# Early row loads of a decoder trunk: spread over the first layer's pieces, two of them made small

**Profile.** The page is one execution under the profiler, slowest core; times in us unless marked ns, Lnnn a source line. Parts: engine busy times, 40 slices in busy tenths (PEclk is TensorE's granted clock), DMA queues, the critical chain, the costliest instruction groups (busy, mean ns, idle before and its releaser), DMA issues.

```text
span 1249.8 us, 17085 instructions
## 1 busy us (share of the span) xinstructions
PE 1211.9 (97%) x5342; PEld 851.1 (68%) x5342; DVE 1084.5 (87%) x1321; ACT 839.5 (67%) x1096; POOL 50.0 (4%) x69
## 2 busy tenths in 40 slices
PE   6999999999989999999999999999999999999997
PEld 2445667888867776776776776776776776776764
DVE  4577898888889878998998998998998998998997
ACT  3125554444465758787777777777777777777875
POOL 0102100000000102000000000000000000000000
PEclk9999999999999999999999999999999999999999
DMA  9998858898859357999999999999999999999980
GB/s 351 351 388 308 257 176 305 294 326 301 325 196 323 135 185 295 384 383 362 386 386 349 385 387 349 384 387 350 384 388 350 383 389 350 384 389 348 399 303 34
DMA packets 196238, 409.59 MB, mean 328 GB/s; under 512 B 6708, under 2 KB 45628, under 8 KB 195940
## 3 DMA queue, kind: packets, MB, share of 16 engines
q1 hardware_dynamic: 192100, 393.82, 86.4%
q0 software_dynamic: 4096, 15.25, 3.7%
HBM read 401.70 MB, written 7.34 MB: 327 GB/s over the span
## 4 chain that ended last, share of the span: by engine, by line
PE 80%; DVE 10%; DMA 3%; ACT 2%; issue 2%; SPq 2%; DVEq 0%; ACTq 0%
PE bank L2047 22%; PE bank L2048 21%; PE bank L2049 21%; PE bank L2220 3%; DVE ada_acc L1400 3%; PE bank L2054 3%; DVE w_lo L1348 3%; PE bank L2058 2%; PE bank L2055 2%; DMA raw<-in_w_ada 2%; SPq L678 1%; DVE more_lo L1348 1%; DMA raw<-in_w_in 1%; PE bank L2554 1%; ACT w_hi L860 1%
## 5 line engine op out<-in xcount | busy, mean ns | idle before, releaser
L1348 DVE TENSOR_TENSOR w_lo<-raw,w_hi 128x1024 fp32r<-128x1024 f32 x366 | 440.9, 1226 | 51.4 <-ACT w_hi L860 49.7
L860 ACT ACTIVATE w_hi<-raw 128x1024 fp32r<-128x1024 f32 x366 | 383.3, 1058 | 130.1 <-PE bank L2049 114.6
L1348 DVE TENSOR_TENSOR more_lo<-raw,more_hi 128x1024 fp32r<-128x1024 f32 x264 | 315.0, 1219 | 12.9 <-ACT more_hi L860 12.2
L860 ACT ACTIVATE more_hi<-raw 128x1024 fp32r<-128x1024 f32 x264 | 276.4, 1061 | 58.9 <-PE bank L2049 58.9
L2047 PE MATMUL bank<-w_hi,hgT_hi 128*96 128x512 f32 x352 | 140.2, 398 | 0.3 <-DVE w_lo L1348 0.3
L2048 PE MATMUL bank<-w_hi,hgT_lo 128*96 128x512 f32 x352 | 139.1, 395 | 0.0
L2049 PE MATMUL bank<-w_lo,hgT_hi 128*96 128x512 f32 x352 | 138.0, 392 | 0.0
L2047 PE MATMUL bank<-more_hi,hgT_hi 128*96 128x512 f32 x320 | 127.2, 397 | 1.2 <-DVE more_lo L1348 1.2
L2048 PE MATMUL bank<-more_hi,hgT_lo 128*96 128x512 f32 x320 | 126.3, 395 | 0.0
L2049 PE MATMUL bank<-more_lo,hgT_hi 128*96 128x512 f32 x320 | 125.4, 392 | 0.0
L1400 DVE SCALAR_TENSOR_TENSOR ada_acc<-raw,silu_c,ada_acc 128x512 f32<-128x512 f32 x152 | 114.7, 755 | 11.8 <-DMA raw<-in_w_ada 4.4
(11 more groups left out here) (340 smaller groups left out, 1749.0 us busy)
## 6 DMA issues: line engine op xcount, KB each, us to landing
raw<-in_moe_w_gate SPq DMA_DIRECT2D x88, 1024.0 KB, 8.7
raw<-in_moe_w_up SPq DMA_DIRECT2D x88, 1024.0 KB, 9.0
raw<-in_moe_w_down SPq DMA_DIRECT2D x88, 1024.0 KB, 9.8
raw<-in_w_ada SPq DMA_DIRECT2D x48, 1024.0 KB, 11.2
raw<-in_w_in SPq DMA_DIRECT2D x20, 1024.0 KB, 11.6
raw<-in_ffn_w_gate SPq DMA_DIRECT2D x11, 1024.0 KB, 5.5
raw<-in_ffn_w_up SPq DMA_DIRECT2D x11, 1024.0 KB, 8.2
raw<-in_ffn_w_down SPq DMA_DIRECT2D x11, 1024.0 KB, 11.0
```

What stands on the lines that cost most here:

```text
L860: act.activation(like(hi_of(s)), src, ACT.Copy).then_inc(hi_done, 1)
L1348: dve.tensor_tensor(like(lo_of(s)), src, like(hi_of(s).bitcast(F32)), ALU.subtract).then_inc(split_done, 1)
```

**Timings so far.**

| what | value |
|---|---|
| median of 3 runs | 1253.24 us (1252.88 to 1253.35) |
| profiled execution, its own time | 1251.67 us |
| its span | 1249.8 us |
| PE, DVE, ACT busy | 97%, 87%, 67% of the span |
| DMA over the span | 409.59 MB, mean 328 GB/s |
| DMA, 32 to 45 us | 387 GB/s, busy share 1.05 |
| DMA, 55 to 65 us | 285 GB/s, busy share 1.05 |
| VectorE busy, 55 to 65 us | 0.50 of 10 us |
| PE busy, 76 to 120 us | 44.00 of 44 us |
| DVE busy, 150 to 190 us | 37.94 of 40 us |
| gain loads to landing, 0 to 120 us | 7.2 / 8.1 / 10.8 us (min / median / max) |

**Computes.**

```
mod = silu(c) @ w_ada[l] + b_ada[l]                  # sh1, sc1, g1, sh2, sc2, g2
h = rmsnorm(x, norm1_g[l]) * (1 + sc1) + sh1
z = h @ w_in[l]                                      # 1024 x 2560: u_a, v_a, q, k, v
# A: causal gate; ws is the lower triangle of gmlp_ws[l], 8 groups of 128 x 128
out_a = gelu(u_a) * (ws @ (rms(gelu(v_a)) * gmlp_vnorm_g[l]) + gmlp_bs[l].T)
# B: 4 heads of two softmax maps
lam = exp(sum(lam_q1[l]*lam_k1[l])) - exp(sum(lam_q2[l]*lam_k2[l])) + lam_init
out_b = rms((p0 - lam * p1) @ v) * diff_subln_g[l] * (1 - lam_init)
x = x + g1 * (concat(out_a, out_b) @ w_out[l])
# then rmsnorm(x, norm2_g[l]), a dense SwiGLU (layer 0) or top-2-of-8 experts (layer 1)
```

**Patch.** The first norm gain is loaded as two rows of 512 values and the gate bias as 16 rows of 128 values, for both layers, at the start and through GpSimd's queue. TensorE turns the bias and spreads the gain over 128 partitions, into PSUM, behind its first w_ada sum; ScalarE copies the three results to SBUF ahead of the row squares. GpSimd's order in the first layer becomes gmlp_ws, vgain, gain, lambda rows, subln. The lambda rows lie elsewhere in SBUF, their dots move from piece 8 to piece 10, and the scaling of subln, with a semaphore of its own, from the mixer rows (piece 8, in the second layer 7) to piece 11.

```diff
...
         at_ada = at[0]
         ada_bias = sb("ada_bias", [P, 2, CB])
         ada_acc = sb("ada_acc", [P, 2, CB])
+        at_sum = at[0]
         sum_hi = sb("sum_hi", [P, CB], F32R)
         sum_lo = sb("sum_lo", [P, 2, CB], F32R, offset=at_ada + 2 * CB * 4)
         at_rows = at[0]
...
         hstat = sb("hstat", [P, 2, 16])
         vgain = sb("vgain", [P, GW], offset=at_ws + NG * P * 2)
         hT = sb("hT", [P, KT, SEQ], offset=base)
-        lam_rows = sb("lam_rows", [P, 4, DEPTH, DH], offset=base + 2 * KT * SEQ * 4 + NT * INW * 4)
+        lam_rows = sb("lam_rows", [P, 4, DEPTH, DH], offset=at_sum)
         raw_ones = sb("raw_ones", [P, P], offset=base + P * 4)
         raw_future = sb("raw_future", [P, P], offset=base + 2 * P * 4)
         raw_ident = sb("raw_ident", [P, P], offset=base + 3 * P * 4)
         c_rows = sb("c_rows", [KT, P], offset=base + 4 * P * 4)
-        bsT = sb("bsT", [P, NG])
+        bs_rows = sb("bs_rows", [DEPTH * NG, P], offset=base + 5 * P * 4)
+        gain_rows = sb("gain_rows", [2, CB], offset=base + 6 * P * 4)
+        bsT = sb("bsT", [P, DEPTH * NG])
 
         qT = sb("qT", [P, NH, SEQ], offset=at_mod + SH1 * D * 4)
         kT = sb("kT", [P, NH, SEQ], offset=at_mod + SC1 * D * 4)
...
         sp_turn = sem("sp_turn")
         first_in = sem("first_in")
         x_in = sem("x_in")
-        gain0_in = sem("gain0_in")
+        small_in = sem("small_in")
+        small_mm = sem("small_mm")
+        small_out = sem("small_out")
         gain_in = sem("gain_in")
         gain_used = sem("gain_used")
         rows_in = sem("rows_in")
...
         consts = sem("consts")
         pool_step = sem("pool_step")
         mixer_in = sem("mixer_in")
+        subln_in = sem("subln_in")
         vgain_in = sem("vgain_in")
         lam_in = sem("lam_in")
         route_in = sem("route_in")
...
                     sp.dma_start(b_rows[0:DEPTH * MOD_BLOCKS, :], t["b_ada"].rearrange("l (j n) -> (l j) n", n=CB))\
                       .then_inc(rows_in, 16)
                 if n == 1:
-                    sp.dma_start(gain[:, :], t["norm1_g"][0].partition_broadcast(P)).then_inc(gain0_in, 16)
                     sp.dma_start(x[:, :, :], t["x"][0].rearrange("(a p) d -> p a d", p=P)).then_inc(x_in, 16)
 
             def load_expert(e, turn):
...
             def load_mixer(layer):
 
                 pool.dma_start(ws_raw[:, :, :], t["gmlp_ws"][layer].rearrange("g a b -> a g b")).then_inc(mixer_in, 16)
-                pool.dma_start(bsT[:, :], t["gmlp_bs"][layer].rearrange("g a -> a g"), allow_slow_non_contiguous=True)\
-                    .then_inc(mixer_in, 16)
-                broadcast(subln[:, :], t["diff_subln_g"][layer], mixer_in)
+
+            def load_subln(layer):
+
+                broadcast(subln[:, :], t["diff_subln_g"][layer], subln_in)
 
             def load_vgain(layer):
 
...
                     va = z[:, a, GW:2 * GW]
                     pool.tensor_tensor(va, va, vgain[:, :], ALU.mult).then_inc(v_step2, 1)
 
+            pool.dma_start(bs_rows[:, :], t["gmlp_bs"].rearrange("l g a -> (l g) a")).then_inc(small_in, 16)
+            pool.dma_start(gain_rows[:, :], t["norm1_g"][0].rearrange("(r n) -> r n", n=CB)).then_inc(small_in, 16)
             pool.wait_ge(consts, 4)
             pool.wait_ge(in0_used, 2)
             load_mixer(0)
+            load_vgain(0)
+            load_gain(1)
             for i, name in enumerate(("lam_q1", "lam_k1", "lam_q2", "lam_k2")):
                 broadcast(lam_rows[:, i, :, :], t[name].rearrange("l n -> (l n)"), lam_in)
-            load_gain(1)
-            load_vgain(0)
+            load_subln(0)
             v_squares(0)
             load_gain(2)
             pool.wait_ge(h_scaled, 5)
             load_mixer(1)
+            load_subln(1)
             pool.dma_start(w_route[:, :, :], t["w_router"][0].rearrange("(k p) e -> p k e", p=P)).then_inc(route_in, 16)
             load_gain(3)
             load_vgain(1)
...
             act.wait_ge(rows_in, 16)
             bias(0)
             bias(1)
+            act.wait_ge(small_mm, 1)
+            act.activation(bsT[:, :], bank[4][:, 0:DEPTH * NG], ACT.Copy).then_inc(small_out, 1)
+            for half in range(2):
+                act.wait_ge(small_mm, half + 2)
+                act.activation(gain[:, CB * half:CB * half + CB], bank[2 + half][:, :], ACT.Copy).then_inc(small_out, 1)
             for layer in range(DEPTH):
                 if layer:
                     in_hi(layer, 0)
...
                         dve.wait_ge(ada_mm, i + 1)
                         norm_no = 2 * layer + (j // 2 == SC2)
                         if norm_no == 0:
-                            dve.wait_ge(gain0_in, 16)
+                            dve.wait_ge(small_out, 3)
                         else:
                             dve.wait_ge(gain_in, 16 * norm_no)
                         half = j % 2
...
                         dve.tensor_tensor(wsT[:, 4 * g:4 * g + 4, :],
                                           bank[4 + g][:, :].rearrange("p (g n) -> p g n", g=4),
                                           upto[:, :].unsqueeze(1).to_broadcast([P, 4, P]), ALU.mult).then_inc(ws_out, 1)
-                    dve.wait_ge(mixer_in, 48 * (layer + 1))
+
+                def subln_scaled():
+
+                    dve.wait_ge(subln_in, 16 * (layer + 1))
                     lam_init = 0.8 - 0.6 * math.exp(-0.3 * layer)
                     then(dve.tensor_scalar(subln[:, :], subln[:, :], 1.0 - lam_init, None, ALU.mult))
 
...
                             ada_half(0, range(4))
                     elif BESIDE_IN[layer][m // 2]:
                         ada_half(m % 2, (2 * q, 2 * q + 1))
-                    if piece == 8 and layer == 0:
-                        lambda_dots()
                     if piece == (7 if layer else 8):
                         mixer_rows()
+                    if piece == 10 and layer == 0:
+                        lambda_dots()
+                    if piece == 11:
+                        subln_scaled()
                     if piece == 11 and layer == 0:
                         keys_copied()
                         lambdas()
...
                         gg = 4 * half + g
                         ug = z[:, :, GD * gg:GD * gg + GD]
                         dve.scalar_tensor_tensor(out=ug, in0=bank[6 + half][:, 2 * GD * g:2 * GD * g + 2 * GD].rearrange("p (a n) -> p a n", a=NT),
-                                                 scalar=bsT[:, gg:gg + 1], in1=ug, op0=ALU.add, op1=ALU.mult).then_inc(ua_done, 1)
+                                                 scalar=bsT[:, NG * layer + gg:NG * layer + gg + 1], in1=ug, op0=ALU.add, op1=ALU.mult).then_inc(ua_done, 1)
                 out_lo(4)
                 mixed_lo(3 * layer + 1)
                 if BESIDE_OUT[layer]:
...
             for n in range(4):
                 for half in range(2):
                     if (n, half) == (3, 1):
+                        pe.wait_ge(small_out, 3)
                         h_transposes(0, 0, 0)
                     ada_first(n, half)
                 if n < 3:
                     first_sum(n)
+                if n == 0:
+                    pe.wait_ge(small_in, 32)
+                    pe.transpose(bank[4][:, 0:DEPTH * NG], bs_rows[:, :], ident[0:DEPTH * NG, 0:DEPTH * NG]).then_inc(small_mm, 1)
+                    for half in range(2):
+                        pe.matmul(bank[2 + half][:, :], ident[0:2, half:half + 1].to_broadcast([2, P]), gain_rows[:, :],
+                                  start=True, stop=True).then_inc(small_mm, 1)
             for layer in range(DEPTH):
                 if layer:
                     ada_sum()
...
 
                 def mixer_turned():
 
-                    pe.wait_ge(mixer_in, 48 * (layer + 1))
+                    pe.wait_ge(mixer_in, 16 * (layer + 1))
                     for half in range(2):
                         for g in range(4):
                             last = pe.transpose(bank[4 + half][:, P * g:P * g + P], ws_raw[:, 4 * half + g, :], ident[:, :])
```

**Predicted.** Up to 118 us: w_ada stream bounds until about 32 us, then TensorE in the first layer's projection. 1253.24 - 0.3 (start) - 0.7 (kT copy), with some weight on more of 2.1 us, gives 1251.9 us, range 1249.6 to 1254.2.

**Effect.** The kernel needs nearly the same time, 0.19% more.

The changed kernel takes 1255.65 us (median of 14 runs, 1254.76 to 1257.32) beside 1253.2 us of the kernel before: a ratio of 1.0019, 95% interval 1.0012 to 1.0026. It is slower by some 2.4 us, outside the range of the prediction. The profiled execution's span grew from 1249.8 to 1252.9 us; both profiled executions are faster than the median of their kernel, by 1.5 us before the change (1251.67 us) and 0.9 us after it (1254.76).

A forecast was written before the change was run, and what follows sets the result against it.

The forecast's parts named there:

- The start: First 26 us: smaller gain transfer saves 1.35 us, nearly all lost to ScalarE's three evictions; 0.3 us gained.
- The wait for wsT: First layer, TensorE's 0.78 us wait for the turned gmlp_ws: goes once the loads are spread.
- the term for the kT copy: First layer, before the scores: lambda rows in at 71 us, scores at 74.7 instead of 75.35; 0.7 us gained of 2.1.
- later stages keep what happens here: After the first scores: TensorE and then VectorE are full, so the 0.7 us gain stays.
- The strongest way to slower: Before first scores: lambda rows take 10.8 us, hold kT copy to about 78.5; 1256 us; slower in all had chance 0.14.

**Why the prediction was wrong.**

It forecast 1251.9 us, with a range of 1249.6 to 1254.2, and the kernel took 1255.65 us, 0.19% more than before. The main cause: GpSimd's new order issues the four lambda rows behind the vgain load, which waits for TensorE's turning of gmlp_ws at 61 us. They land at 73 us, VectorE stands 7.31 us before their dot products, and the copy of kT (the turned keys, without which TensorE can't begin the scores), next but a few in VectorE's order, starts at 76.29 instead of 74.52 us. TensorE idles 4.39 us and then works at a granted clock of 0.57. With only the dots moved behind the kT copy the kernel took 1250.83 us, beside 1252.62 of the kernel before; with the old order of loads and dots, and the small rows kept, 1250.72 beside 1253.47; with the new order alone, without the small rows, 1257.2 beside 1253.47. So the order of loads and dots made the loss, and the small rows are a gain.

- The start: that the 1.35 us saved by the smaller gain transfer would be nearly lost, because ScalarE's three evictions delay its row squares and bias rows. Right in its mechanism: bias rows at 22.06 us (forecast 22), VectorE's third block at 22.86 (22.8). The size, 0.2 us gained at the first product with w_in (forecast 0.3), is that of one execution: with the same start, five other profiles have that product between 31.28 and 32.16 us, as against 32.38 and 32.52 in the two profiles with the old start, so the gain is 0.2 to 1.2 us.
- The wait for wsT, the turned gmlp_ws: that it goes, because the old loads "with the 4-byte bias columns" starve VectorE for 9.74 us and the spread ones don't. The wait of 0.78 us went, and VectorE's w_ada chunk came at 58.84 us instead of 65.23; but the columns were not the reason. With the columns gone and the old order of loads kept, VectorE still stood 9.73 us and TensorE 0.52; with the columns kept and the new order VectorE stood 5.25 us and TensorE not at all. The slow stretch is found behind the other row loads, wherever they are issued: before the change the queues moved 285 GB/s between 55 and 65 us; after it 382 there, but 267 between 65 and 73 us, behind the issues at 61 to 65. The spread moved it; it didn't remove it.
- The step that failed is the term for the kT copy: the last lambda row issued near 64 us, "7 us to landing, a little below the row", in at 71, scores at 74.7. The issue was right, 63.64 us, and the path too; the landing took 9.36 us. I took a value under the median of the two lam_q loads, 7.5 us, though the load that is waited for is the last lam_k, whose own row in the same view had 8.5. The slowest of the four counts: before the change too the last one took 9.3 us, and the median hid that. With 9.3 us in place of 7 the same sum has the scores at 77.0 us, and they started at 77.12: 0.7 us of forecast gain became 1.77 us of loss. Part of the 9.36 us is the 512 KB gain load in front: with it moved behind the lambda rows the last of them took 8.2 us, the dots started at 71.04 us, about 2 us sooner, and the time was 1252.95 us. The links behind the dots, 1.2 + 1.57 + 0.22 + 0.69 us and the gaps between them, took 77.12 - 73.09 = 4.0 us, as against 3.7.
- The term that was missing: the clock. The sum took the two groups of scores at their old 2.65 us; they took 4.21, because TensorE's granted clock was 0.57 behind the idle stretch, mostly 1.2 GHz. That is 1.56 us of the loss of 3.33 us seen when TensorE is back at its products (81.33 instead of 78.00 us). With 17 matmuls without use in the wait, and nothing else changed, the scores still started at 77.00 us, the clock stayed at 1.00 and the kernel took 1253.75 us, 1.9 us less by the medians. The Trainium skill, in "TensorE: Matmul & The Clock Gate", section "What's actually happening", says that "the default state is throttled, and activity releases the throttle"; this trace agrees, with 0.57 behind 4.39 us of idleness and 1.00 where that time was filled.
- That later stages keep what happens here: right for the two profiled executions, as the difference of 3.33 us at 81 us is 3.1 us at the end of the span. The medians differ by 2.4 us only; the profile before the change is of an execution 1.5 us under its median, and where the usual execution lost that is not known.
- The strongest way to slower named this path, lambda rows that land late and hold the kT copy, and put it at 1256 us. Its path is what happened; that its time fits is partly luck. It had the rows land near 75 us and the kT copy end near 78.5; they landed at 73 and the copy ended near 77, and the lower clock, which it didn't name, made up the rest. All that is slower by over 0.2% had a chance of 0.14. The measured 0.19% stays, just, within the 0.2% that had 0.60, though outside the range.

**What to carry to other kernels.**

A load that is moved behind another load takes on all that the other one waits for; ask where the first use stands in its engine's order, and what else stands behind that use. Spreading loads can move the stretch in which the queues are slow instead of removing it; look at what stands in its new place. Reckon a group of loads by its last landing under the traffic of that moment, not by a median of the group. If the sum leaves a matmul engine idle for microseconds, add the lower clock behind it as a term of its own; moving a wait behind the copy that the other engine needs can be worth more than moving the load.

**What the runs showed of the hardware that I had not expected.**

- The lower clock doesn't follow from the length of the idle stretch alone. At the same place, TensorE's wait before the first scores, idle stretches of 4.39 and 4.42 us were followed by a granted clock of 0.57 and 0.50 between 77 and 81 us. One of 2.33 us (scores from 74.29 us) was followed by 0.83 and 0.75 between 73 and 77 and between 77 and 81 us, one of 2.70 us (from 75.06) by 0.96 and 0.61, one of 1.44 us (from 74.03) by 0.84 and 0.73; but one of 1.69 us (from 74.43) and the 1.32 us of the kernel before by 1.00 in both.
- The five 64 KB loads that GpSimd issues between 62 and 65 us in the changed kernel took 7.0 to 9.4 us to landing while the DMA engines' busy share was between 1.01 and 1.06. The last of the four lambda rows was the slowest of them in every kernel: 9.2 to 10.0 us, wherever they were issued, and 8.2 with the 512 KB gain load moved behind them. The Trainium skill, "DMA: Bandwidth & Descriptors", section "Anatomy of one DMA — SWDGE (gpsimd) path", gives 2.0 us plus the bytes over 436 GB/s for one DMA, which for 64 KB would be an estimate of 2.15 us; under this traffic the measurement differs and decides.
- The start varies between executions: the first eight matmuls took 6.42 us in the profile of the change, and 5.60 us in that of the same kernel with the lambda loads moved forward, though the programs are the same up to there. The first product with w_in started at 32.15 and 31.28 us. Before the change such a difference didn't come through: with the old start the eight took 6.29 and 5.80 us in two profiles, TensorE then waited 2.13 and 2.70 us for the next w_ada chunk, and the product started at 32.38 and 32.52 us.
